# First attention of a long decoder kernel placed between the halves of three projections

**Profile.** One profiled execution on the slowest core, in us unless ns is written; L12 is line 12 of the kernel. 1 busy time (PEld: TensorE's weight loads), 2 busy tenths in 40 slices (PEclk: granted clock), 3 DMA queues, 4 the chain that ended last, 5 costly groups with the idle time before them and its releaser, 6 DMA issues. The chain is left out here.

```text
span 2202.8 us, 36763 instructions
## 1 busy us (share of the span) xinstructions
PE 2112.6 (96%) x12918; PEld 1876.2 (85%) x12918; DVE 1593.2 (72%) x2335; ACT 1295.9 (59%) x1991; POOL 14.7 (1%) x35
## 2 busy tenths in 40 slices
PE   7999998999999999999999899899999998999998
PEld 6999987999999999888888697778887896788886
DVE  4665466589987888555555498599998564799996
ACT  4334544444557777444444555488886564688884
POOL 1000000000000000000000000000000000000000
PEclk8999999999999999999999999899999998899999
DMA  5445523455554444555555431299998541499994
GB/s 187 169 160 168 171 77 115 165 177 184 181 172 137 142 141 138 193 194 194 190 192 195 146 115 67 68 347 364 367 361 318 174 140 49 161 366 362 367 364 173
DMA packets 119652, 437.94 MB, mean 199 GB/s; under 512 B 13482, under 2 KB 13525, under 8 KB 118896
## 3 DMA queue, kind: packets, MB, share of 16 engines
q1 hardware_dynamic: 117504, 426.82, 55.4%
q0 software_dynamic: 2032, 9.54, 1.3%
HBM read 432.63 MB, written 3.67 MB: 198 GB/s over the span
## 5 line engine op out<-in xcount | busy, mean ns | idle before, releaser
L530 ACT ACTIVATE wh<-ring 128x1024 fp32r<-128x1024 f32 x812 | 856.7, 1059 | 549.4 <-PE bank L779 542.0
L536 DVE TENSOR_TENSOR lows<-ring,wh 128x1024 fp32r<-128x1024 f32 x372 | 454.3, 1224 | 316.6 <-ACT wh L530 315.4
L777 PE MATMUL bank<-xh,wh 128*128 128x256 f32 x2080 | 602.3, 290 | 24.2 <-DVE xl L588 13.1
L778 PE MATMUL bank<-xl,wh 128*128 128x256 f32 x2080 | 591.9, 285 | 0.0
L536 DVE TENSOR_TENSOR wl<-ring,wh 128x1024 fp32r<-128x1024 f32 x440 | 530.9, 1223 | 81.9 <-ACT wh L530 75.9
L779 PE MATMUL bank<-xh,lows 128*128 128x256 f32 x1824 | 519.5, 285 | 0.0
L777 PE MATMUL bank<-wh,xh 128*128 128x512 f32 (+1 forms) x1232 | 469.8, 381 | 3.9 <-DVE xl L2515 1.3
L779 PE MATMUL bank<-wh,xl 128*128 128x512 f32 (+1 forms) x1232 | 465.3, 378 | 0.0
L777 PEld LDWEIGHTS bank<-xh,wh 128*128 128x128 f32 x2080 | 402.7, 194 | 29.6 <-issue 23.3
L778 PEld LDWEIGHTS bank<-xl,wh 128*128 128x128 f32 x2080 | 402.7, 194 | 2.5 <-issue 2.4
L779 PEld LDWEIGHTS bank<-xh,lows 128*128 128x128 f32 x1824 | 353.4, 194 | 0.0
(11 more groups left out here) (330 smaller groups left out, 2086.5 us busy)
## 6 DMA issues: line engine op xcount, KB each, us to landing
ring<-in_weights SPq DMA_DIRECT2D x812, 512.0 KB, 4.2
bias_rows<-big POOLq DMA_DIRECT2D x1, 1536.0 KB, 6.3
h<-in_x POOLq DMA_DIRECT2D x1, 1024.0 KB, 8.4
big<-in_keys POOLq DMA_DIRECT2D x1, 1024.0 KB, 5.4
kept_h<-big POOLq DMA_DIRECT2D x1, 1024.0 KB, 5.0
h<-kept_h POOLq DMA_DIRECT2D x1, 1024.0 KB, 5.0
pre_t<-in_last POOLq DMA_DIRECT2D x1, 1024.0 KB, 5.0
att_t<-bias_rows POOLq DMA_DIRECT2D x8, 128.0 KB, 2.4
```

Source lines behind the costliest of these rows:

```text
L530: nc.scalar.activation(hi, ring[:, x % RING, :], ACT.Copy).then_inc(hi_ready, 1)
L536: nc.vector.tensor_tensor(lo, ring[:, x % RING, :], hi.bitcast(F32), ALU.subtract)\
L777: nc.tensor.matmul(out, w[0], x[0], start=start, stop=False, **kw)
L778: nc.tensor.matmul(out, w[0], x[1], start=False, stop=False, **kw)
```

**Timings so far.**

| what | value |
|---|---|
| time, median of 3 runs | 2204.57 us (2203.13 to 2208.32) |
| profiled execution: its own time / its span | 2204.61 us / 2202.8 us |
| granted TensorE clock, mean | 0.976 |
| busy over the span: PE, DVE, ACT | 96%, 72%, 59% |
| projections `gc`, `ga`, `conv_out`: one half on TensorE (splits that follow it start so far apart) | 2.88 us |
| first high splits of `conv_out`'s halves start | 270.59, 274.53, 277.58, 280.46 us |
| attention: its first exponential's table load / first matmul of `attn_out` | 293.06 us / 350.11 us |
| last copy to `o_t`: start and length | 348.78 us, 0.27 us |
| a tile of 256 keys on DVE: mask (two operations), maximum, reciprocal, normalise | 0.69, 0.41, 0.95, 0.16, 0.62 us |
| a tile of 256 keys on ACT: exponential, its accumulator read | 0.94, 0.19 us |
| low split of one half (DVE), high split (ACT) | 1.22, 1.06 us |
| 350.10 to 364.00 us (`attn_out`): DVE busy, ACT busy | 12.92, 8.71 us |
| `attn_out` on DVE for one unit: two low splits, two merging operations | 2.36, 0.68, 0.69 us |

**Computes.**

```python
proj = u @ w_in                       # b, c, xc gates, q, k, v, g_conv, g_attn
y_conv = (b_gate * conv) @ w_conv_out
# 3 groups (dilations 1, 4, 16) x 8 heads of 64, causal, at most 128 steps back
s = einsum(q, k) * Dh ** -0.5         # masked by group
m, l = max(s), sum(exp(s - m))        # per group, query and head
o = einsum(softmax over the keys of the three groups together, v)
y_attn = o.reshape(B, S, 512) @ w_attn_out
merged = (sigmoid(g_conv + gate_bias[0]) * y_conv
          + sigmoid(g_attn + gate_bias[1]) * y_attn)
return merged @ w_out
```

**Patch.** The attention's tiles are grouped in pairs of two heads (p = head pair and query block, 8 pairs). After certain halves of the 24 halves of `gc`, `ga` and `conv_out`, TensorE does the scores, the transposes or the values of one pair; the tables `SCORES_AFTER`, `TURNED_AFTER` and `VALUES_AFTER` say after which. Scores of the two heads, which lie in partitions 0 to 63 and 64 to 127, are now issued in turn. The projections have banks 0 and 1, the pairs banks 2 to 7. The gates leave their banks by plain copies; the sigmoids are taken later in two runs, those of `gc` after half 12's step, those of `ga` on ScalarE behind the high parts of `o_t` and ahead of the splits for `attn_out`. The split of `conv` is no longer alone between the `ga` and `conv_out` halves; scores of a pair stand beside it on TensorE. The work of each operation is otherwise unchanged.

```diff
+BESIDE = ("gc", "ga", "conv_out")
+SCORES_AFTER = [0, 3, 6, 9, 12, 15, 17, 20]
+TURNED_AFTER = [2, 5, 8, 11, 14, 17, 19, 22]
+VALUES_AFTER = [3, 6, 9, 12, 15, 18, 20, 23]
...
+        def beside_bank(unit):
+
+            return bank[unit % 2]
+
+        def pair_banks(p, a):
+
+            return [bank[3 + 2 * a], bank[4 + 2 * a]] if p % 2 else [bank[2 + 5 * a]]
+
+        def pairs_after(table, n):
+
+            return [p for p, at in enumerate(table) if at == n]
...
-            for name in ("gc", "ga"):
-                for j in range(4):
-                    project(name, j)
-            for j in range(4):
-                project("conv_out", j, "conv")
...
+            def scores(p):
+
+                hp, qt = divmod(p, TT)
+                n = (qt + 1) * P
+                if p == 0:
+                    pe.wait_ge(rot_done, 12)
+                    for unit in range(U0["v"], U0["v"] + 6):
+                        evacuated(pe, unit)
+                if p >= 2:
+                    pe.wait_ge(o_done, 2 * (p - 1))
                 for g in range(GROUPS):
-                    ft = g * 4 + hd // 2
-                    out = bank[3 + i % 2 * 2 + g // 2][:, g % 2 * T:g % 2 * T + n]
-                    last = nc.tensor.matmul(out, qk[row:row + HD, ft, qt * P:(qt + 1) * P],
-                                            qk[row:row + HD, 12 + ft, 0:n], start=True, stop=True)
-                last.then_inc(s_ready, 1)
-
-            tb = [(0, 1), (2, 7)]
-
-            def blocks(i):
-                return [(g, kt) for g in range(GROUPS) for kt in range(tiles[i][1] + 1)]
-
-            def transposes(i):
-                pe.wait_ge(p_ready, i + 1)
-                if i >= 2:
-                    pe.wait_ge(o_done, i - 1)
-                for n, (g, kt) in enumerate(blocks(i)):
-                    last = nc.tensor.transpose(bank[tb[i % 2][n // 4]][:, n % 4 * P:n % 4 * P + P],
-                                               pr1[:, i % 2, g, kt * P:(kt + 1) * P], ident)
-                last.then_inc(t_ready, 1)
-
-            def values(i):
-                hd, qt = tiles[i]
-                pe.wait_ge(pt_ready, i + 1)
-                bl = blocks(i)
-                for n, (g, kt) in enumerate(bl):
-                    at = (g * HEADS + hd // 2 * 2) * HD
-                    last = nc.tensor.matmul(bank[tb[i % 2][1]][:, T:T + P], v1[:, kt, at:at + P],
-                                            pt1[:, i % 2, n * P:(n + 1) * P],
-                                            start=(n == 0), stop=(n == len(bl) - 1))
-                last.then_inc(pv_done, 1)
-
-            for unit in range(U0["attn_out"] - UNIT_BANKS, U0["attn_out"]):
-                evacuated(pe, unit)
-            scores(0)
-            scores(1)
-            for i in range(len(tiles)):
-                if i + 2 < len(tiles):
-                    scores(i + 2)
-                if i >= 1:
-                    values(i - 1)
-                transposes(i)
-            values(len(tiles) - 1)
-
+                    for a in range(2):
+                        row = slice(a * HD, (a + 1) * HD)
+                        home = pair_banks(p, a)
+                        out = home[g // 2][:, g % 2 * T:g % 2 * T + n] if qt else home[0][:, g * P:(g + 1) * P]
+                        last = nc.tensor.matmul(out, qk[row, g * 4 + hp, qt * P:(qt + 1) * P],
+                                                qk[row, 12 + g * 4 + hp, 0:n], start=True, stop=True)
+                        if g == GROUPS - 1:
+                            last.then_inc(s_ready, 1)
...
+            def transposes(p):
+                for a in range(2):
+                    pe.wait_ge(p_ready, 2 * p + a + 1)
+                    for n, (g, kt) in enumerate(blocks(p)):
+                        last = nc.tensor.transpose(pair_banks(p, a)[n // 4][:, n % 4 * P:n % 4 * P + P],
+                                                   pr1[:, a, g, kt * P:(kt + 1) * P], ident)
+                    last.then_inc(t_ready, 1)
+
+            def values(p):
+                for a in range(2):
+                    pe.wait_ge(pt_ready, 2 * p + a + 1)
+                    bl = blocks(p)
+                    for n, (g, kt) in enumerate(bl):
+                        at = (g * HEADS + p // 2 * 2) * HD
+                        last = nc.tensor.matmul(pair_banks(p, a)[-1][:, 3 * P:4 * P], v1[:, kt, at:at + P],
+                                                pt1[:, a, n * P:(n + 1) * P],
+                                                start=(n == 0), stop=(n == len(bl) - 1))
+                    last.then_inc(pv_done, 1)
+
+            for n in range(24):
+                name, j = BESIDE[n // 8], n % 8 // 2
+                chunk, unit = C0[name] + j, U0[name] + j
+                if n % 2 == 0:
+                    evacuated(pe, unit - (3 if n < 4 else 2))
+                w = [v.rearrange("p (k n) -> p k n", k=DT) for v in arrived(2 * chunk + n % 2)]
+                for k in range(DT):
+                    if n == 16:
+                        split_in("conv", k, DT)
+                    last = three(beside_bank(unit)[:, n % 2 * T:(n % 2 + 1) * T], [v[:, k, :] for v in w],
+                                 [v[:, k, :] for v in (xh, xl)], k == 0, k == DT - 1)
+                last.then_inc(half_done, 1)
+                for p in pairs_after(VALUES_AFTER, n):
+                    values(p)
+                for p in pairs_after(TURNED_AFTER, n):
+                    transposes(p)
+                for p in pairs_after(SCORES_AFTER, n):
+                    scores(p)
+            for j in (2, 3):
+                evacuated(pe, U0["conv_out"] + j)
...
-            for name, dst, b0 in (("gc", sig_c, 0), ("ga", sig_a, 8)):
-                for j in range(4):
-                    ahead(name, j)
-                    computed(sc, name, j)
-                    for n in range(2):
-                        ins = act_(dst[:, 2 * j + n, :], unit_bank(U0[name] + j)[:, n * T:(n + 1) * T],
-                                   ACT.Sigmoid, bias=V("gate_bias", b0 + 2 * j + n))
-                    free(ins, U0[name] + j)
-            for j in range(1, 4):
-                evacuated(sc, U0["b"] + j)
-            split_x_hi(sc, "conv", conv)
-            for j in range(4):
-                ahead("conv_out", j)
...
+            def pair_steps(n):
+
+                for p in pairs_after(VALUES_AFTER, n):
+                    out1(2 * p)
+                    out1(2 * p + 1)
+                for p in pairs_after(TURNED_AFTER, n):
+                    copy_t1(2 * p)
+                    copy_t1(2 * p + 1)
+                for p in pairs_after(SCORES_AFTER, n):
+                    exp1(2 * p)
+                    exp1(2 * p + 1)
+
+            def gate_out(j, name, dst):
+
+                computed(sc, name, j)
+                free(act_(dst[:, 2 * j:2 * j + 2, :],
+                          beside_bank(U0[name] + j)[:, :].rearrange("p (a b) -> p a b", a=2), ACT.Copy),
+                     U0[name] + j)
+
+            def gate_sigmoids(j, name, dst, b0):
+
+                evacuated(sc, U0[name] + j)
+                for k in (2 * j, 2 * j + 1):
+                    ins = act_(dst[:, k, :], dst[:, k, :], ACT.Sigmoid, bias=V("gate_bias", b0 + k))
+                ins.then_inc(gate_sig, 1)
+
+            for n in range(24):
+                if n == 16:
+                    gate_out(3, "ga", sig_a)
+                    for j in range(1, 4):
+                        evacuated(sc, U0["b"] + j)
+                    split_x_hi(sc, "conv", conv)
+                split_hi(sc, 2 * C0["gc"] + n + 2)
+                if n % 2 == 0 and 2 <= n <= 8:
+                    gate_out(n // 2 - 1, "gc", sig_c)
+                if n % 2 == 0 and 10 <= n <= 14:
+                    gate_out(n // 2 - 5, "ga", sig_a)
+                pair_steps(n - 1)
+                if n == 12:
+                    for j in range(4):
+                        gate_sigmoids(j, "gc", sig_c, 0)
+            pair_steps(23)
             sc.wait_ge(o_done, n1)
             computed(sc, "conv_out", 3)
             split_x_hi(sc, "attn", o_t, kt=4)
+            for j in range(4):
+                gate_sigmoids(j, "ga", sig_a, 8)
...
-            masked(0)
-            for i in range(n1):
-                if i + 1 < n1:
-                    masked(i + 1)
-                normal(i)
...
+            def merge_conv(j):
+
+                computed(ve, "conv_out", j)
+                ve.wait_ge(gate_sig, j + 1)
+                free(vx.tensor_tensor(merged[:, 2 * j:2 * j + 2, :], sig_c[:, 2 * j:2 * j + 2, :],
+                                      pair(beside_bank(U0["conv_out"] + j)[:, :]), ALU.mult),
+                     U0["conv_out"] + j)
+
+            for n in range(24):
+                if n == 16:
+                    split_x_lo(ve, "conv", conv)
+                begun = pairs_after(SCORES_AFTER, n - 1)
+                for p in begun:
+                    masked(2 * p)
```

(81 more changed lines are left out.)

**After the run.** The edit saved 0.73% of the run time.

| | before | after |
|---|---|---|
| time, median | 2204.33 us (2203.13 to 2208.32) | 2188.81 us (2187.52 to 2190.60) |
| profiled execution: own time / span | 2204.61 / 2202.8 us | 2190.60 / 2188.8 us |
| granted TensorE clock, mean | 0.976 | 0.974 |
| the same split of the v projection starts at | 204.97 us | 202.72 us |
| first matmul of `attn_out` | 350.11 us | 326.30 us |

The change makes the kernel 15.5 us faster: ratio 0.9927, 95% interval 0.9910 to 0.9944.

What follows compares the result with a forecast made beforehand. TensorE was taken to bound this part before and after. Before 55.6 + 1.4 = 57.0 us; after 41.5 - 1.5 + 4 + 1.8 + 5 = 50.8 us; gain 6.2, kept 5.5: 2199 us, range 2190 to 2207.

Steps and rivals of the forecast that it cites:

- TensorE bounds this part: Projections and attention: TensorE bounds both before and after; interleaving removes only its waits and run-outs from the attention's 55.6 us.
- the overlap of the two heads: Attention scores: issuing two heads in turn in different array halves may let them overlap, counted as 1.5 us of gain.
- the second run of sigmoids: On ScalarE ahead of attn_out's splits: eight sigmoids and a table load push the end by 5 us.
- the size of that work: Attention on TensorE: weight loads of some 38 us whole, plus 3.5 us for switches between steps, 41.5 us.
- pairs of 256 keys: Attention: VectorE's masks, maxima, split and normalising against two halves of 5.8 us; 1 us wait, four times, 4 us.
- the gap at conv: Where conv is split: a TensorE gap of 1.4 us, which goes because scores stand beside it.
- the drain behind the last values: End of the attention: the drain stays after the change, 1.8 us.
- the first run of sigmoids: On ScalarE: it finds idle time there and costs nothing.
- The strongest way to the other side: ScalarE's queue makes 24 halves late by 0.5 us each, 12 us, giving 2211 us; slower overall had chance 0.14.
- small waits: In-order queues: of the 6.2 us gain, only 5.5 us was kept to allow for these.

**Why the forecast was too small.**

The prediction forecast a gain of 5.5 us; the change gave 15.5 us. Its direction was right, and so was its idea that TensorE bounds this part and that only waits can be removed. Several of its sizes were wrong, the overlap of the two heads most of all. The main cause of the measured outcome is that TensorE, which bounds this part of the kernel, now does the first attention between the projections' halves, with hardly any waits, and that it does the scores of two heads at the same time. From the v projection to `attn_out` this took 21.6 us off; the second run of sigmoids gave 5.4 us back. With the overlap taken away from seven of the eight pairs, the stretch grew by 8.6 us, and 13.0 us of the 21.6 us were left.

From the first matmul of `gc` to the first of `attn_out` it is 128.6 us before (from 221.50 us) and 107.0 us after (from 219.26 us). Of this, 24 halves of 2.88 us, 69.1 us, are projections in both kernels. What is left for attention and gaps is 59.5 us before and 37.9 us after:

| part of the stretch | before | after | difference |
|---|---|---|---|
| weight loads of scores | 14.1 | 7.3 | 6.8 |
| weight loads of values and transposes | 26.9 | 24.6 | 2.3 |
| gap at the split of conv, idle and lower clock | 4.0 | 0 | 4.0 |
| waits, drain and switches in the attention (the remainder) | 14.5 | 6.0 | 8.5 |

The 4.0 us of the gap are 2.3 us idle and 1.7 us lost at the lower clock (4 us at 0.57). The last column sums to the 21.6 us. The rows for the attention before also hold 1.7 us for the clock of 0.72 from 301 to 307 us, which had no counterpart after. The first row goes by weight loads only; the 8.6 us above go by the whole stretch and also hold the switches into seven more scores steps (1.4 us).

- **That TensorE bounds the part and only its own work must stay: right, but the size of that work was low.** Interleaving left the attention's loads in place and removed the waits. With the overlap of heads taken away (the second head's scores moved behind three full-height matmuls) the stretch was still 13.0 us shorter than before's 145.1 us. For this work the prediction took the loads in the rows up to 342 us, 36.3 us, as seven and a half of eight heads and made some 38 us of them. Those rows held all 96 loads of scores, but only 114 of 144 of values and 63 of 72 of transposes; the whole was 41.0 us.
- **That issuing the two heads in turn gains 1.5 us: wrong, and the largest miss.** The loads of the scores fell from 14.1 to 7.3 us, since 64 rows of the array serve one head and the other 64 the other. With the heads kept apart they took 13.3 us again, the stretch grew by 8.6 us and the time went from 2186.76 to 2197.11 us on one chip. The prediction had the right idea and gave no reason for its size; half of the 14.1 us of loads would have been 7 us. The Trainium skill, "TensorE: Matmul & The Clock Gate", "Part 3: Packing small matmuls — row/col tiling", says that matmuls in different row groups run concurrently in the array. The traces agree: 96 loads of 187 ns in 7.3 us, and 12 matmul records of two heads in 1.57 us where 6 of one head took 1.56 us. They add that the order need not be strict: heads one behind the other, but neighbours, still overlapped to 10.6 us.
- **That pairs of 256 keys wait 1 us each, 4 us in all: wrong.** A single wait for VectorE of 0.7 us is left on TensorE's matmuls. The estimate let the second head's normalisation hold up the whole step; in the kernel the first head's transposes wait for the first head alone, and they cover the second. For the first such pair the rows show it: the first head's normalisation ends at 241.28 us, TensorE starts its transposes at 241.34 us, and the second head's ends at 242.01 us, before the first head's six transposes are through. No run tried this by itself.
- **That the gap at conv is 1.4 us: wrong in size.** It was 2.3 us idle, and then the clock ran at its lower level, 1.2 GHz, for part of 271 to 275 us, which cost 1.7 us more. The rows that the prediction had were the starts of ScalarE's splits, which do not show TensorE standing still, and it left the clock out. With nothing beside the split of conv the gap (4.2 us) and the lower clock (0.54 for 3.5 us) came back and the stretch grew by 4.9 us.
- **That the drain behind the last values is 1.8 us: near.** It is 1.4 us.
- **That the first run of sigmoids is free: right.** No wait of TensorE stands beside it. **That the second costs 5 us: right in size, in part by luck.** It was 5.4 us in one execution and 4.5 us in another (`attn_out` to `w_out` 23.6 and 22.7 us, 18.3 us before). The prediction put all of it down to the late splits. These made TensorE wait 3.0 us more in both; the rest, 2.4 and 1.5 us, is the lower clock that followed the wait of 4.2 us. Moved behind half 19's step the run cost 0.3 us, `attn_out` to `w_out` fell from 23.6 to 18.2 us, and the kernel took 2184.03 us.
- **The strongest way to the other side, late splits for lack of room in ScalarE's queue: it did not occur.** No half of the 24 waited for its split.

By the sum as the prediction had it: after 50.8 us, measured 43.3 us (37.9 and the sigmoids' 5.4); before 57.0 us, measured 59.5 us. The step that failed is the term for the overlap of the two heads, 1.5 us in the prediction, where the loads alone gave 6.8 us and the run with the heads kept apart 8.6 us for seven pairs. With the waits for the normalisation (4 us predicted, 0.7 us measured) it makes more than the 7.5 us by which the sum after was too large; the loads that the prediction took too low, 38 instead of 41.0 us, work the other way. The sum before was 2.5 us too small, by the gap at conv (1.4 instead of 4.0 us). The prediction also held back 0.7 of its 6.2 us for small waits. The 0.7 us between 16.2 us by the stretches and 15.5 us by the medians are within what executions differ by: two profiled executions of the kernel after agree to 0.03 us in the stretch to `attn_out`, but their own times are 2190.60 and 2185.78 us.

Is it the pairing or the placing? Both. The overlap itself does not need the placing: with pairs in turn but the attention still alone the scores' loads fell to 8.7 us. But in that run each tile's values stood right behind its transposes, TensorE waited 12.3 us for ScalarE's copies, the granted clock was 0.51 from 295 to 312 us, and the kernel took 2213.03 us, 0.33% more than before. Whether pairs in turn would pay without the placing in an order that covers these copies stays open.

**What to carry to other kernels.**

Where a small latency-bound stage stands behind long dense work on the bounding engine, put its steps between pieces of that work, with enough of it between two dependent steps; what is gained is the waits, the run-outs and also the time at the lower clock that can follow a gap. Where two products contract over 64 rows each, make them neighbours in different halves of the array: look in the rows whether two products take as long as one (here 1.57 us for two heads, 1.56 us for one). Before moving a block of ScalarE work "to the end", look at what stands behind it in the queue; here eight sigmoids were free among the halves and cost 4.5 to 5.4 us ahead of the splits.

**What the runs showed of the hardware.**

- Two heads' scores, on rows 0 to 63 and 64 to 127, ran together even when issued one head behind the other: 96 loads filled 7.3 us in turn, 10.6 us in sequence and 13.3 us with full-height matmuls between them. Over 256 keys the matmuls of two heads took 1.57 us in turn and 2.10 us in sequence; those of one head took 1.56 us.
- Going to half-height matmuls left the weight path idle for about 0.18 us each time: 1.4 us for 8 steps, 2.8 us for 15. The Trainium skill, "TensorEngine Tiling (Array Packing)", "Key Properties", says that changing the tiling mode drains TensorE; the two totals agree with that.
- An idle gap of 2.3 us was followed by the lower clock (0.57 over 271 to 275 us), and so was one of 4.2 us behind the first 24 of `attn_out`'s 96 matmuls, in all five profiled executions that had it, but for different lengths: the same 96 matmuls kept TensorE busy for 14.63 us in one execution and 13.68 us in another, against 12.19 us without the gap. TensorE does not have to be idle for long stretches to stay there: with pairs in turn and the attention alone, the clock fell after waits of 0.87 and 1.79 us that stood close together, and was 0.51 over 17 us in which TensorE was busy 13.75 us.
- Executions of one kernel differ by where the clock falls in later stages: the same 461 matmuls took 103.1 us at a mean granted clock of 0.92 and 106.1 us at 0.89, in executions of 2185.78 and 2190.60 us. Stretches between fixed instructions repeat within 0.1 us where the clock is the same, and settle what the medians cannot.
